# Gated DeltaNet rounds of a hybrid decoder step: the Gram of the next head inside the inverse, a second buffer for it, and the projections in the order k, q and gate, v

### What is the reference?

```python
def gated_delta_chunked(q, k, v, g, beta, S0):
    ...
    decay = jnp.where(tril, jnp.exp(jnp.where(tril, diff, 0.0)), 0.0)
    kb = k * beta[..., None]
    A = jnp.where(strict, jnp.einsum('bnhid,bnhjd->bnhij', kb, k) * decay, 0.0)
    rhs = jnp.concatenate([v * beta[..., None], kb * jnp.exp(gc)[..., None]], axis=-1)
    sol = lax.linalg.triangular_solve(A + jnp.eye(C, dtype=A.dtype), rhs, left_side=True, lower=True)
    ...
    def step(S, inp):
        v_new = u_i - jnp.einsum('bhcd,bhde->bhce', w_i, S)
        o_i = jnp.einsum('bhcd,bhde->bhce', qg_i, S) + jnp.einsum('bhij,bhje->bhie', aqk_i, v_new)
        S = S * dch_i[..., None, None] + jnp.einsum('bhcd,bhce->bhde', kd_i, v_new)
        return S, o_i
# in block(): proj = h @ w_in; q, k, v = silu(causal_dwconv(proj ...)), q and k divided by their norms
```

### Which lines change?

The Gram matrices of the next head are computed inside the inverse of the present one: the keys are turned (tk) before xa, and their products (kk) stand between xb and xc; VectorE does the second half of it (gram) before it subtracts for xc, and ScalarE squares the keys after the first slot. For that amat has two buffers, and Pp moves to the space of another tile. The slots p and xb are gone, the one that held 37 of the pace is split into pb (10) and cr (27), the last after c21. The projections come in the order k, q and gate, v, where they were q and gate, k, v, and an own step is counted as 22 where it was 15. The differences and exponentials of the decay masks come a chunk earlier in the scan.

```diff
--- before.py
+++ after.py
@@ -226,12 +226,13 @@
         dec1 = gbr
         kT.append(carve(T))
         Y, vb = carve(T), carve(T)
-        X, Wx, Y0, Pp = (carve(NC * HALF) for _ in range(4))
+        X, Wx, Y0 = (carve(NC * HALF) for _ in range(3))
         p21 = Wx[0:HALF, :]
         vnew = [carve(P) for _ in range(2)]
         Sst = [carve(P) for _ in range(2)]
+        amats = [carve(T)]
         assert cut[0] >= TABLES + TABLES_N
-        amat, sqj = carve(T), carve(T)
+        amats, sqj = [carve(T)] + amats, carve(P)
         kd = [carve(T) for _ in range(2)]
         dec2, egq = [carve(OWN) for _ in range(3)], [carve(OWN) for _ in range(2)]
         qg, otok = carve(OWN), carve(P)
@@ -240,7 +241,8 @@
         qsum, osum, orec = (carve(1) for _ in range(3))
 
 
-        X0, inv_zeros = overlay("X0", "yb", 0, NC * HALF), overlay("inv_zeros", "yb", 0, T)
+        X0, Pp = (overlay(n, "yb", i * NC * HALF, NC * HALF) for i, n in enumerate(("X0", "Pp")))
+        inv_zeros = overlay("inv_zeros", "yb", 0, T)
         blk_a, blk_t, blk_p = (overlay(n, "yb", T + i * 2 * P, 2 * P)[0:HALF] for i, n in enumerate(("blk_a", "blk_t", "blk_p")))
         zrow = overlay("zrow", "yb", T + 6 * P, P)
         qT.append(overlay("q2", "yb", T + 7 * P, OWN))
@@ -424,13 +426,13 @@
             frees[slot] = unit
 
 
-        G_SLOTS = ["ty", "p", "xa", "xb", "xc", "yt", "pb", "vn0", "su0"] + [f"{n}{c}" for c in range(1, NC) for n in ("ks", "vn", "su")]
+        G_SLOTS = ["ty", "xa", "xc", "yt", "pb", "cr", "vn0", "su0"] + [f"{n}{c}" for c in range(1, NC) for n in ("ks", "vn", "su")]
         SLOT_N = len(G_SLOTS)
-        G_PACE = {"ty": 5, "p": 10, "xa": 10, "xb": 10, "xc": 10, "yt": 10, "pb": 37}
+        G_PACE = {"ty": 10, "xa": 15, "xc": 10, "yt": 10, "pb": 10, "cr": 27}
         SCAN_PACE = 10
-        DVE_ROOM = {"ty": 1, "p": 1, "xa": 1, "xb": 1, "xc": 2, "yt": 3, "pb": 1, "vn": 2, "ks": 1, "su": 1}
-        DIFF_AT, EXP_AT = ("vn3", "vn5"), ("su5", "su6", "su7")
-        SPLIT_COST, OWN_COST = 32, 15
+        DVE_ROOM = {"ty": 1, "xa": 1, "xc": 2, "yt": 3, "pb": 2, "cr": 2, "vn": 2, "ks": 1, "su": 1}
+        DIFF_AT, EXP_AT = ("vn2", "vn4"), ("su4", "su5", "su6")
+        SPLIT_COST, OWN_COST = 32, 22
 
 
         S_STEPS = ["tb", "tx", "cb", "y", "z", "fs"]
@@ -448,11 +450,11 @@
 
             split = [f"k{h}_{n}" for n in range(NG)] + [f"v{h}_{n}" for n in range(NG)]
             own = [f"q{h}", f"gg{h}"]
-            return own + split if h else split + own
+            return split[:NG] + own + split[NG:] if h else split + own
 
         ROUNDS = range(-1, GH_N)
         G_WORK = {it: gdn_units(it + 2) for it in range(-1, GH_N - 2)}
-        G_WORK[-1] = G_WORK[-1][:2 + NG] + GATES[:2] + G_WORK[-1][2 + NG:]
+        G_WORK[-1] = G_WORK[-1][:NG + 2] + GATES[:2] + G_WORK[-1][NG + 2:]
         G_WORK[GH_N - 2] = GATES[2:]
         G_WORK[GH_N - 1] = [f"{t}0_{n}" for t in ("B", "xa") for n in range(NG)]
         G_WORK[GH_N] = []
@@ -540,7 +542,7 @@
         def mix_no(kind, i):
             if kind in S_MIX:
                 return 4 * GH_N + 6 * i + S_MIX.index(kind) + 1
-            return 4 * i + ("qgkv" if i else "kvqg").index(kind) + 1
+            return 4 * i + ("kqgv" if i else "kvqg").index(kind) + 1
 
 
         ROOTS = ["x0", "x1", "k0", "k1"] + [n for h in range(2, GH_N) for n in (f"k{h}", f"o{h - 2}")]
@@ -762,7 +764,7 @@
                 h = it
                 own = it >= 0
                 if own:
-                    k_, v_, q_, kd_ = kT[h % 3], vT[h % 2], qT[h % 3], kd[h % 2]
+                    k_, v_, q_, kd_, amat = kT[h % 3], vT[h % 2], qT[h % 3], kd[h % 2], amats[h % 2]
                     pe.wait_ge(x0_loaded, 32 * (h + 1))
                     by_halves(f"ty.{h}", lambda c, e: halves(X0, c, e), own_ident)
                 fill(it, "ty")
@@ -775,19 +777,24 @@
                     taken(f"ty.{h}")
                     by_halves(f"p.{h}", lambda c, e: amat[e * HALF:(e + 1) * HALF, c * P + e * HALF:c * P + (e + 1) * HALF],
                               lambda c, e: halves(Y0, c, e))
-                fill(it, "p")
-                if not own:
-                    gram_turned(0)
-                    gram(0)
-                for kind, src, held in (("xa", X0, "p"), ("xb", Wx, "xa"), ("xc", Wx, "xb")):
-                    if own:
-                        taken(f"{held}.{h}")
-                        by_halves(f"{kind}.{h}", lambda c, e: halves(Pp, c, e), lambda c, e: halves(src, c, e))
-                        if kind == "xc":
-                            pe.wait_ge(mixed, mix_no("q", h))
-                            hand(f"qk.{h}", lambda bk: [pe.matmul(bk[:, 0:P], cols(k_, NC - 1), q_, start=True, stop=True)])
-                            hand(f"tq.{h}", lambda bk: [pe.transpose(bk[:, 0:P], q_, ident[:, :])])
-                    fill(it, kind)
+                if h + 1 < GH_N:
+                    gram_turned(h + 1)
+                if own:
+                    taken(f"p.{h}")
+                    by_halves(f"xa.{h}", lambda c, e: halves(Pp, c, e), lambda c, e: halves(X0, c, e))
+                fill(it, "xa")
+                if own:
+                    taken(f"xa.{h}")
+                    by_halves(f"xb.{h}", lambda c, e: halves(Pp, c, e), lambda c, e: halves(Wx, c, e))
+                if h + 1 < GH_N:
+                    gram(h + 1)
+                if own:
+                    taken(f"xb.{h}")
+                    by_halves(f"xc.{h}", lambda c, e: halves(Pp, c, e), lambda c, e: halves(Wx, c, e))
+                    pe.wait_ge(mixed, mix_no("q", h))
+                    hand(f"qk.{h}", lambda bk: [pe.matmul(bk[:, 0:P], cols(k_, NC - 1), q_, start=True, stop=True)])
+                    hand(f"tq.{h}", lambda bk: [pe.transpose(bk[:, 0:P], q_, ident[:, :])])
+                fill(it, "xc")
                 if own:
                     taken(f"xc.{h}")
                     by_halves(f"yt.{h}", lambda c, e: halves(X, c, e), own_ident)
@@ -797,16 +804,13 @@
                     hand(f"pb.{h}", lambda bk: (
                         pe.matmul(bk[0:HALF, c * HALF:(c + 1) * HALF], amat[HALF:P, c * P:c * P + HALF],
                                   Y[HALF:P, c * P + HALF:(c + 1) * P], start=True, stop=True) for c in range(NC)))
-                if own and h + 1 < GH_N:
-                    gram_turned(h + 1)
+                fill(it, "pb")
                 if own:
                     taken(f"pb.{h}")
                     hand(f"c21.{h}", lambda bk: (
                         pe.matmul(bk[0:HALF, c * HALF:(c + 1) * HALF], X[0:HALF, c * HALF:(c + 1) * HALF],
                                   p21[:, c * HALF:(c + 1) * HALF], start=True, stop=True) for c in range(NC)))
-                if own and h + 1 < GH_N:
-                    gram(h + 1)
-                fill(it, "pb")
+                fill(it, "cr")
                 for c in range(NC):
                     if c:
                         if own:
@@ -1302,11 +1306,11 @@
 
 
 
-            def squares(name, sums, n, at_=0):
+            def squares(name, sums, n, junk_):
 
                 bk = look(act, name)
                 for i in range(n):
-                    ins = act.activation(cols(sqj, at_ + i), cols(bk, i), ACT.Square, accum_out=sums[:, i:i + 1])
+                    ins = act.activation(cols(junk_, i), cols(bk, i), ACT.Square, accum_out=sums[:, i:i + 1])
                 return ins
 
             def root_of(name, dst, n, scale):
@@ -1336,7 +1340,7 @@
             def gram(a):
 
                 for j in range(2):
-                    squares(f"tk{j}.{a}", ksum[:, 4 * j:4 * j + 4], 4, 4 * j).then_inc(ksum_ready, 1)
+                    squares(f"tk{j}.{a}", ksum[:, 4 * j:4 * j + 4], 4, half(kd[a % 2], j).rearrange("p c i -> p (c i)")).then_inc(ksum_ready, 1)
 
             def gram_root(a):
 
@@ -1353,16 +1357,14 @@
                 if own:
                     move(f"ty.{h}", Y0, lambda bk: bk)
                 fill(it, "ty")
-                fill(it, "p")
-                if not own:
-                    gram(0)
-                    gram_root(0)
+                if h + 1 < GH_N:
+                    gram(h + 1)
+                    gram_root(h + 1)
                 fill(it, "xa")
-                fill(it, "xb")
                 if own:
                     if h:
                         act.wait_ge(osum_ready, h)
-                    squares(f"tq.{h}", qsum, 1).then_inc(done(f"tq.{h}"), 1)
+                    squares(f"tq.{h}", qsum, 1, sqj).then_inc(done(f"tq.{h}"), 1)
                     freed(act, f"tq.{h}")
                 fill(it, "xc")
                 if own:
@@ -1372,17 +1374,14 @@
                 fill(it, "yt")
                 if own:
                     move(f"pb.{h}", p21, lambda bk: bk[0:HALF, :])
-                if own and h + 1 < GH_N:
-                    gram(h + 1)
+                fill(it, "pb")
                 if own:
                     bk = look(act, f"c21.{h}")
```

(41 more changed lines are left out.)

### What does the profiler show before the change?

The page is one execution under the profiler, slowest core; times in us unless marked ns, Lnnn a source line. Parts: engine busy times, 40 slices in busy tenths (PEclk is TensorE's granted clock), DMA queues, the critical chain, the costliest instruction groups (busy, mean ns, idle before and its releaser), DMA issues.

```text
span 1225.5 us, 22893 instructions; the slowest of 8 cores (1207.3 to 1225.5 us)
## 1 busy us (share of the span) xinstructions
PE 1147.4 (94%) x9285; PEld 1090.9 (89%) x9285; DVE 589.0 (48%) x1300; ACT 419.8 (34%) x976; POOL 185.1 (15%) x332
## 2 busy tenths in 40 slices
PE   3998899999999986999999999999979999999997
PEld 2888789898989976899999999999968899889997
DVE  3465466666666641355676576666632411301001
ACT  6543344345344431343424434344351100221001
POOL 0143142231331402011111021111000000000000
PEclk9999899999999998899999999999979989989998
DMA  7317124124223245032312312222094289949991
GB/s 193 83 53 192 29 68 124 49 63 124 54 55 100 72 124 129 18 106 55 106 40 69 109 35 74 75 68 74 1 296 149 96 249 292 312 131 274 291 307 47
DMA packets 188398, 146.66 MB, mean 120 GB/s; under 512 B 32315, under 2 KB 184620, under 8 KB 188166
## 3 DMA queue, kind: packets, MB, share of 16 engines
q1 hardware_dynamic: 121618, 97.97, 27.3%
q10 hardware_dynamic: 66676, 47.22, 14.1%
HBM read 135.83 MB, written 9.40 MB: 119 GB/s over the span
## 4 chain that ended last, share of the span: by engine, by line
PE 78%; DVE 8%; ACT 6%; DMA 5%; POOL 2%; issue 2%; ACTq 0%; SPq 0%; DVEq 0%; POOLq 0%
PE psum L997 12%; PE psum L590 11%; PE psum L592 10%; PE psum L591 10%; PE psum L610 5%; PE psum L1071 5%; PE psum L754 4%; PE psum L909 2%; PE psum L878 2%; PE psum L915 2%; PE psum L833 1%; DVE arena L1772 1%; ACT arena L1309 1%; DMA d_low<-arena 1%; PE psum L814 1%
## 5 line engine op out<-in xcount | busy, mean ns | idle before, releaser
L590 PE MATMUL psum<-xh,wh 128*128 128x346 f32 x960 | 330.4, 344 | 4.8 <-DVE arena L1740 4.5
L591 PE MATMUL psum<-xl,wh 128*128 128x346 f32 x960 | 309.6, 323 | 0.0
L592 PE MATMUL psum<-xh,wl 128*128 128x346 f32 x960 | 309.6, 322 | 0.0
L590 PEld LDWEIGHTS psum<-xh,wh 128*128 128x128 f32 x960 | 182.9, 191 | 6.8 <-issue 5.5
L591 PEld LDWEIGHTS psum<-xl,wh 128*128 128x128 f32 x960 | 182.9, 191 | 0.4
L592 PEld LDWEIGHTS psum<-xh,wl 128*128 128x128 f32 x960 | 182.2, 190 | 0.0
L2134 POOL TENSOR_TENSOR wl<-slab,wh 128x1024 fp32r<-128x1024 f32 x40 | 95.7, 2392 | 560.2 <-ACT wh L1142 560.1
L1587 DVE SCALAR_TENSOR_TENSOR arena<-psum,ct,arena 128x342 f32<-128x342 f32 (+2 forms) x243 | 132.3, 548 | 92.8 <-ACT arena L1173 85.5
L1135 ACT ACTIVATE arena<-psum 128x128 f32<-128x128 f32 (+8 forms) x134 | 52.9, 402 | 165.0 <-PE psum L824 94.1
L1173 ACT ACTIVATE arena<-psum,ct 128x342 f32<-128x342 f32 (+2 forms) x134 | 81.9, 613 | 75.6 <-PE psum L592 74.1
L997 PE MATMUL psum<-arena,pair 128*128 128x129 f32 x896 | 102.6, 277 | 0.3 <-ACTq L1543 0.3
(11 more groups left out here) (373 smaller groups left out, 1550.9 us busy)
## 6 DMA issues: line engine op xcount, KB each, us to landing
pair<-in_w_in ACTq DMA_DIRECT2D x26, 1024.0 KB, 5.7
slab<-in_w_in ACTq DMA_DIRECT2D x38, 512.0 KB, 4.1
pair<-in_w_ff_up SPq DMA_DIRECT2D x16, 1024.0 KB, 7.6
pair<-in_w_ff_down SPq DMA_DIRECT2D x16, 1024.0 KB, 8.9
pair<-in_w_ssm_up SPq DMA_DIRECT2D x8, 1024.0 KB, 7.6
arena<-in_x_rows SPq DMA_DIRECT2D x8, 512.0 KB, 10.2
arena<-d_gc SPq DMA_DIRECT2D x8, 512.0 KB, 5.4
d_low<-arena SPq DMA_DIRECT2D x8, 512.0 KB, 3.4
```

Of the source, the lines that this page charges most:

```text
L590: pe.matmul(out, w_hi, x_hi, start=(k == 0), stop=False)
L591: pe.matmul(out, w_hi, x_lo, start=False, stop=False)
L592: mm = pe.matmul(out, w_lo, x_hi, start=False, stop=(k == KT - 1))
```

### How fast was the old version?

| | us |
|---|---|
| median of 2 runs | 1229.53 (1227.91 to 1231.14) |
| the profiled execution | 1227.37 |
| its span, slowest core (5) | 1225.5 |
| spans of the 8 cores | 1207.3 to 1225.5 |
| PE busy | 1147.4 (94%) |
| DVE busy | 589.0 (48%) |
| ACT busy | 419.8 (34%) |
| POOL busy | 185.1 (15%) |

### What was expected?

TensorE was taken to bound the changed rounds, busy 94.65 of 97 us in two full rounds. The sum 1229.5 - 13 + 15 came near 1231; with part perhaps hidden, it predicted 1229 us, between 1215 and 1242.

### Faster or slower?

Run time went up by 3.0%.

| | before | after |
|---|---|---|
| median, us | 1230.39 (10 runs, 1225.27 to 1242.98) | 1275.67 (13 runs, 1258.96 to 1392.09) |
| ratio | | 1.0296, 95% interval 1.0240 to 1.0351 |
| profiled execution, us | 1227.37 | 1275.67 |
| median span of its 8 cores, us | 1218.2 | 1253.0 |
| ACT_TABLE_LOAD in a round | 2 | 4 |

The kernel is slower by 3%. In many executions some cores show a lower granted clock (0.81) for a while, also in stretches that no edit touches, so the medians are of all runs, the ratios leave out the runs that this lengthens most, and what follows is read from cores and rounds without it: core 5 after (1252.7 us; cores 0 and 1, at 1273 us, have it late) beside core 5 before (1225.5 us).

What follows compares the result with a forecast made beforehand.

Steps and rivals of the forecast that it cites:

- The last round wins 7.4 us, and about 4 us of clock.: Last round: the Gram ends about 9 us sooner, so TensorE's 7.4 us wait for X0 goes; about 4 us clock returns.
- The wait for the finished rows may shrink by 2 us.: TensorE's wait for the finished rows, 4.3 us in six rounds, may shrink by 2 us.
- Between xb and the subtraction of xc VectorE does 4.2 us of work while TensorE has 2.5 us: 1.7 us a round.: Inside the inverse: TensorE's work covers 2.5 of VectorE's 4.2 us, adding 1.7 us of wait in seven rounds, 12 us.
- ScalarE finishes the first k unit with the next weights ahead of p21: some 0.5 us in six rounds.: In the inverse, just ahead of p21: ScalarE's k unit and weights copy add some 0.5 us in six rounds, 3 us.
- The clock was counted as a gain only.: Stretch behind the last round's idle time, granted clock 0.93 over 95 us: about 4 us put back, no clock loss counted.
- Work is only moved, and slots that change from fp32 to fp32r in the inverse are paid back in the scan.: Changed rounds: no work removed; slots changing from fp32 to fp32r in the inverse are paid back in the scan.
- the 5.2 us for X0 there would stay: Ahead of round 0: the other 5.2 us of TensorE's wait for X0 stay.
- The strongest way to the other side: Each round's first split unit waits for GpSimd's low weights, 3 us in seven rounds; VectorE waits at 3 us: about 1256 us.

### Why was the prediction wrong?

The prediction was 1229 us, between 1215 and 1242, with 0.88 on a time within 2%; the kernel takes 1275.7 us against 1230.4, ratio 1.030 (1.024 to 1.035).

**The main cause.** Moving the Gram and turning the order of the projections put more work of ScalarE and VectorE between TensorE's short, dependent steps of the inverse and the scan. A full round went from 48.9 to 54.9 us. TensorE's idle time in it went from 1.0 to 5.1 us; 2.65 us of that is one wait ahead of c21, the product that joins the halves of the inverse, until ScalarE has copied its operand p21 out of PSUM. Within or just behind that wait TensorE's granted clock fell to half in 40 rounds of 40, for 5.4 us each, where it had fallen in none; the 1.9 us by which a round grew beside the idle time go with it. The matmuls themselves were as many as before. With the copy of p21 put ahead of ScalarE's other work and two square roots put side by side again, which saves two table loads a round, the clock fell in no round and a round took 51.9 us, half of the loss. On core 5, whose span grew by 27 us, the full rounds 1 to 5 lost 30 us; it lost another 5 us ahead of round 0, 4 us in round 0 and 1 us behind the GDN part, and won 13 us in rounds 6 and 7.

**"The last round wins 7.4 us, and about 4 us of clock."** Right for core 5, from whose rows it was worked out. There the wait for X0, the solved blocks that the last round starts from, is gone, round 6 went from 56.5 to 48.8 us, and the last round took 5 us less at a granted clock of 1.00 in place of 0.89. On the others this wait had been 1.6 to 8.3 us; it is gone there too, but round 6 took 6 us more on core 3, 4.0 us of it in waits for weights of the gates where it had 1.0 before, and 4 us more on core 4, and in the mean of eight cores round 6 won 0.6 us and the last round 3.3 us. A row of the slowest core isn't a row of the program.

**"The wait for the finished rows may shrink by 2 us."** It shrank by more: 4.3 us in six rounds before, 0.3 us once after.

**"Between xb and the subtraction of xc VectorE does 4.2 us of work while TensorE has 2.5 us: 1.7 us a round."** (xb and xc are the last two refining products of the inverse.) The wait is there, in seven rounds, but it is 0.75 us, 5.6 us in all where the sum had 12. VectorE's part was sized well: from 256.5 us, the end of the subtraction of xb, to 260.9 us are 4.4 us. TensorE's cover was not: the Gram's products that stand between xb and xc ran for 2.05 us, till xc began at 257.6 us, 1.1 us after that subtraction, where the sum let xc begin at once. So this term was twice too large.

**"ScalarE finishes the first k unit with the next weights ahead of p21: some 0.5 us in six rounds."** This is the step that failed. The place was right and the size wrong by more than five times: 2.65 us in each full round, 16.9 us in seven rounds, where the sum had 3 us. The term had the copy of the k unit and of the weights (0.64 and 0.94 us; a unit is a finished part of a projection). It left out that the tanh of the v tile (1.06 us) falls into the same place of ScalarE's queue, ahead of p21, and that it now needs a table load of 1.28 us, as the root for the Gram has been taken just before it. A round had 2 loads and has 4. With the two roots side by side again and nothing else changed it had 2, and the wait ahead of c21 fell from 2.65 to 1.35 us, by one load. The Trainium skill, page "ScalarE: Activation LUTs", section "What ACT_TABLE_LOAD costs", gives 1283 ns for the load itself, and 1283 ns is the mean of each row of table loads in these traces. Its section "Table sets: the hidden batching unit" puts tanh and sqrt in different sets and says to batch calls by set; the four loads of a round are that rule broken, and the two roots together are that rule kept.

**The clock was counted as a gain only.** This is the second step that failed. The forecast put 4 us back at the end and nothing on the other side, though it had TensorE wait 2.2 us more in each round. With a wait of 1.7 us ahead of c21 added to the kernel before, and nothing else changed, the clock fell in 28 of 40 rounds and a round took 3.4 us more, half of it waiting and half of it clock. With p21 copied out first the falls went from 40 of 40 to 11 of 30 rounds, though the idle time went only from 5.1 to 4.6 us, and a round from 54.9 to 53.3 us. With p21 first and the two roots side by side there were none in 40 rounds, with 4.0 us of idle time left. So it is not the sum of idle time in a round that brings the clock down here. Nor is it the place in the inverse: with p21 first each of the 11 falls began 0.1 to 1.2 us behind a wait of 1.55 us for the finished rows, at the start of the scan. All 136 falls that were counted, in five kernels, began within the longest wait of their round or at most 2.1 us behind its end, and that wait was 1.35 to 2.65 us long. Length alone doesn't order them: 1.35 us ahead of c21 was followed by a fall in 32 of 40 rounds, 1.55 us for the finished rows in 11 of 30, and 1.2 us for the finished rows in none of 40. What of the work around the wait decides stays open. The Trainium skill, page "TensorE: Matmul & The Clock Gate", section "Terms", prices a throttled stretch at its length times one less the granted share, here 0.5. In the kernel before with the added wait the trace agrees: 3.7 us at half, 1.8 us lost. In the changed kernel it is less: 5.4 us at half, 0.65 us of them idle, and 1.9 us more in a round beside the idle time.

**"Work is only moved, and slots that change from fp32 to fp32r in the inverse are paid back in the scan."** Half right. TensorE has the same matmuls, and a round less its idle time is 47.9 us before and 49.8 us after, which the 5.4 us at half clock cover. But the order alone, with the Gram where it was, made a round 51.2 us, 2.2 us more, 1.8 of them idle, without any fall of the clock. The k units' copies and taps now come in the inverse and the first chunks, and TensorE waits 0.6 to 0.7 us each for VectorE and ScalarE ahead of pb (the product whose result is p21) and of ks and su, two of the three steps of a chunk of the scan. In the changed kernel the tanh of k, behind a table load, holds up the third, vn, for 0.9 us a round. The order also took the cover from the gates' weights: they are used right behind q and gate, whose place in memory they take, and TensorE waits 10.1 us for them ahead of round 0. The forecast said that the 5.2 us for X0 there would stay; they went, and this wait came.

**The strongest way to the other side** was named as low weights from GpSimd late in each round, 3 us in each of seven rounds, with waits on VectorE of 3 us, for 1256 us (its own terms come to 1259 us or more). The trace has the wait for low weights once, 0.9 us, and the waits on VectorE within the inverse are 0.75 us. The side was right and the cause another.

What stays open: how the 3 us a round that are left with p21 first and the roots side by side (51.9 against 48.9 us) divide between the order and the Gram. Alone, the order costs 2.2 and the Gram's move 4.5 us a round, together 6.0, so they overlap. Of the 4.0 us of idle time there, the waits for the finished rows (1.2 us) and ahead of vn (0.9 us) still stand behind ScalarE's copies, table loads, roots and tanh, and 1.6 us behind VectorE. No kernel with only VectorE's part of the Gram moved back was run, and none with ScalarE's tanh moved away from both places.

### What carries over to other kernels?

When work moves into a chain of short dependent steps, write out the queue of every helper engine at each hand-over, with what the slots put there (copies, weights, and above all functions that need another table), and count the table loads of a round before and after. A wait of 1.4 to 2.7 us in such a chain was paid about twice here, since the clock fell with it: 1.7 us added to the kernel before cost 3.4 us. Moving one item ahead in a queue only moves the wait (from c21 to the finished rows); taking a table load out shortened it by 1.3 us. Take gains from a wait on the slowest core only after looking how long it is on the others and what comes late there next.

### What did the runs show of the hardware?

That a wait of 1.35 us, in a stretch in which TensorE works in short groups, goes with half clock in 32 of 40 rounds was not expected, nor that 4.0 us of idle time a round, in pieces of 0.2 to 1.4 us and mostly in the scan, goes with none. Each table load took 1.28 us, and what follows it on ScalarE began 0.01 or 0.02 us behind its end in the rows shown here. Nor is the length of a fall the same in each round, so equal rounds of one run differ by up to 1.5 us (54.3 and 55.8 us on core 5 after).
